# The second mixer's input, value and output products made as three products of rounded parts and remainders, with four heads' norm moved into retention

## The diff under test

Each of the 32 weight slots is rounded to fp32r by ScalarE (`high`) and the remainder is left in the ring by VectorE (`low`); the normed inputs and the merged heads get the same two parts. Each float32 product becomes three fp32r products: rounded by rounded, remainder of the weight by rounded, rounded by remainder of the input. To make room, the tables' sources come in five loads, the tables are computed one part per slot beside the products, and the context's norm comes after the first unit. The rotations follow two units later, not one. The norm of the four attention heads moves into the steps of retention, into banks 0 and 1.

```diff
+        x_high = over("x_high2", [P, KD, S], arena_at)
+        c_high = over("c_high", [P, KD, NC_], rv_at)
+        h_low = over("h_low", [P, KD, NT], hT_at)
+        ring_low = over("ring_low2", [P, RING2, SLOT], ring_at)
+        in_high = over("in_high", [P, 2, SLOT], mixed_at)
+        out_high = over("out_high", [P, 4, SLOT], arena_at + 2048 * 4)
+        mixed_high = over("mixed_high2", [P, 2 * AH, S], Fx_at)
+        mixed_low = over("mixed_low2", [P, 2 * AH, S], mixed_at)
+
+        def weight_high(j):
+            return in_high[:, j % 2, :] if j < WO0 else out_high[:, j % 4, :]
...
-                pe.wait_ge(s["ctx_add"], KD - 1)
+                def context_norm():
+                    pe.wait_ge(s["ctx_add"], KD - 1)
+                    norm_columns(nc, s, bank, one, sqc, NC_ // P, 8).then_inc(s["norm_sum"], 1)
+                    norm_rows(pe, nc, s, bank, ident, 1, hr, CH, 5)
+                    pe.wait_ge(s["norm_rec"], 1)
+                    norm_rows(pe, nc, s, bank, ident, 2, hcr, NC_ // P, 3)
...
-                    w = slot(sl)
+                    slot(sl)
+                    wh, wl, b = weight_high(sl), ring_low[:, sl % RING2, :], bank[u % 2][:, 0:n]
+                    hh = x_high if a == NC_ else c_high
+                    pe.wait_ge(s["w_high_a"], sl + 1)
                     for k in range(KD):
                         if u == 0:
                             pe.wait_ge(s["h_ready"], k + 1)
                         if u == CTX_UNIT:
                             pe.wait_ge(s["h_ready"], KD + k + 1)
-                        last = mm(bank[u % 2][:, 0:n], w[:, k * P:(k + 1) * P], hT[:, k, a:a + n], start=(k == 0),
-                                  stop=(k == KD - 1))
+                        first = mm(b, wh[:, k * P:(k + 1) * P], hh[:, k, 0:n], start=(k == 0), stop=False)
                         if k == 0:
-                            release(last)
+                            release(first)
+                    pe.wait_ge(s["w_low_v"], sl + 1)
+                    for k in range(KD):
+                        mm(b, wl[:, k * P:(k + 1) * P], hh[:, k, 0:n], start=False, stop=False)
+                    for k in range(KD):
+                        if u == 0:
+                            pe.wait_ge(s["h_low_v"], k + 1)
+                        if u == CTX_UNIT:
+                            pe.wait_ge(s["h_low_v"], KD + k + 1)
+                        last = mm(b, wh[:, k * P:(k + 1) * P], h_low[:, k, a:a + n], start=False, stop=(k == KD - 1))
                     last.then_inc(s["proj_mm"], 1)
                     if u + 1 == UP or UNITS[u + 1][0] != sl:
                         held.append(sl)
+                    if u == 0:
+                        context_norm()
                     for n_r in range(len(ROPES)):
-                        if rope_unit(n_r) == u - 1:
+                        if rope_unit(n_r) == u - 2:
...
+                                first = mm(bank[2 + t], hh, wh[:, cols], start=(k == 0), stop=False)
                                 if kk == 0:
-                                    release(last)
+                                    release(first)
+                                mm(bank[2 + t], hh, wl[:, cols], start=False, stop=False)
+                                last = mm(bank[2 + t], h_low[:, k, t * P:(t + 1) * P], wh[:, cols], start=False,
...
+                def head_columns(first):
+                    for h in range(first, first + AH):
+                        pe.wait_ge(s["sq_a"], h + 1)
+                        for c in range(CH):
+                            last = mm(bank[7][:, 4 * h + c:4 * h + c + 1], hT[:, h, c * P:(c + 1) * P], one, start=True, stop=True)
+                    last.then_inc(s["hsum_mm"], 1)
+
+                def head_row(h):
+                    pe.wait_ge(s["hsum_v"], 1 + h // AH)
+                    if h % AH >= 2:
+
+                        pe.wait_ge(s["head_v"], h - 1 if h - 2 < AH else AH + 2 * (h - 2 - AH) + 1)
+                    elif h == 0:
+                        pe.wait_ge(s["att_v"], AH)
+                    elif h == AH:
+                        pe.wait_ge(s["head_v"], AH)
+                    for c in range(CH):
+                        last = mm(bank[h % 2][:, c * P:(c + 1) * P], rnn[:, 4 * h + c:4 * h + c + 1].to_broadcast([P, P]),
+                                  ident, start=True, stop=True)
+                    last.then_inc(s["hrow_mm"], 1)
...
+                    if n == 5:
+                        pe.wait_ge(s["at_a"], 2 * len(ITEMS))
+                        head_columns(0)
+                    if n in (8, 10, 12, 14):
+                        head_row((n - 8) // 2)
...
+                for o in range(KD):
+                    if o == 0:
+                        pe.wait_ge(s["head_v"], AH + 2 * (AH - 2) + 1)
+                    elif o == 1:
+                        pe.wait_ge(s["head_v"], AH + 2 * (AH - 1) + 1)
                     else:
-                        pe.wait_ge(s["att_v"], 2 * AH)
-                    for c in range(CH):
-                        last = mm(bank[2 + h % 2][:, c * P:(c + 1) * P], rnn[:, 4 * h + c:4 * h + c + 1].to_broadcast([P, P]),
-                                  ident, start=True, stop=True)
-                    last.then_inc(s["hrow_mm"], 1)
-                for o in range(KD):
-                    if o >= 2:
                         pe.wait_ge(s["x_done"], o - 1)
-                    w = slot(WO0 + o)
+                    slot(WO0 + o)
+                    wh, wl = weight_high(WO0 + o), ring_low[:, o % RING2, :]
+                    pe.wait_ge(s["w_high_a"], WO0 + o + 1)
+                    pe.wait_ge(s["w_low_v"], WO0 + o + 1)
                     for k in range(KD):
                         if o == 0:
-                            pe.wait_ge(s["head_v"], k + 1 if k < AH else AH + 2 * (k - AH + 1))
-                        last = mm(bank[o % 2], w[:, k * P:(k + 1) * P], mixed[:, k, :], start=(k == 0), stop=(k == KD - 1))
+                            pe.wait_ge(s["m_high_a"], k + 1)
+                        first = mm(bank[o % 2], wh[:, k * P:(k + 1) * P], mixed_high[:, k, :], start=(k == 0), stop=False)
                         if k == 0:
-                            release(last)
+                            release(first)
+                        mm(bank[o % 2], wl[:, k * P:(k + 1) * P], mixed_high[:, k, :], start=False, stop=False)
+                        if o or k < AH:
+                            if o == 0:
+                                pe.wait_ge(s["m_low_v"], k + 1)
+                            last = mm(bank[o % 2], wh[:, k * P:(k + 1) * P], mixed_low[:, k, :], start=False, stop=(k == KD - 1))
...
+                def high(j):
+                    act.wait_ge(w_ready[j % RING2], 16 * (j // RING2 + 1))
+                    if WO0 <= j < WO0 + 4:
+                        act.wait_ge(s["pv_mm"], AH)
+                    elif j >= WO0:
+                        act.wait_ge(s["slot_used"], j - 3)
+                    elif j >= 2:
+                        act.wait_ge(s["slot_used"], j - 1)
+                    af(weight_high(j), ring[:, j % RING2, :], ACT.Copy).then_inc(s["w_high_a"], 1)
+
+                high(0)
+                for k in range(KD):
+                    act.wait_ge(s["h_scaled"], k + 1)
+                    act.wait_ge(s["mods"], 5)
+                    af(x_high[:, k, :], XS(k), ACT.Identity, bias=mod[:, M_SHIFT1 + k, 0:1]).then_inc(s["h_ready"], 1)
...
+                def low(j):
+                    dve.wait_ge(s["w_high_a"], j + 1)
+                    v.tensor_tensor(ring_low[:, j % RING2, :], ring[:, j % RING2, :], weight_high(j), ALU.subtract
+                                    ).then_inc(s["w_low_v"], 1)
+
+                low(0)
                 for k in range(KD):
...
+                    dve.wait_ge(s["h_ready"], k + 1)
+                    v.scalar_tensor_tensor(h_low[:, k, NC_:NT], XS(k), mod[:, M_SHIFT1 + k, 0:1], x_high[:, k, :], ALU.add,
+                                           ALU.subtract).then_inc(s["h_low_v"], 1)
+                low(1)
...
+                for j in range(WO0):
+                    if j == RV0 - 1:
+                        evict_rows(0)
+                    if j == 0:
+                        context()
+                    if j + 2 < WO0:
+                        low(j + 2)
+                    if j == 0:
+                        context_low()
+                    if j in (1, 2):
+                        dve.wait_ge(s["norm_row"], 3)
+                        residual(j - 1)
+                    if j == 4:
+                        soft()
+                    for n in range(len(ROPES)):
+                        if (DQ0, DK0, RK0, RQ0)[("q", "k", "rk", "rq").index(ROPES[n][0])] + ROPES[n][1] == j - 1:
+                            rope_v(n)
+                    if j >= TABLE0:
+                        table(j - TABLE0)
+                evict_rows(1)
...
+                    if n == 7:
```

(159 more changed lines are left out.)

149 lines of the change are left out of this document (69 added, 80 removed).

## What the kernel has to compute

```python
def hybrid_layer_2(...):
    hx = modulate(rmsnorm_2(x, norm1_g), sh1, sc1)
    hc = modulate(rmsnorm_2(xc, norm1_g), csh1, csc1)
    dq_x, dk_x, dv_x, rq_x, rk_x, rv_x, rg_x = project_heads(hx, w_in)   # p = h @ w_in, split
    dq_c, dk_c, dv_c, rq_c, rk_c, rv_c, rg_c = project_heads(hc, w_in)
    ...
    att_x = lax.map(lambda qb: diff_attend(qb, k_all, v_all, lam), q_blocks)
    ...
    ret_c, ret_x = bidir_retention(rq_c, rk_c, rv_c, rq_x, rk_x, rv_x, logg_f, logg_b)
    y_x = mixer_merge(att_x, ret_x, rg_x, lam_init, dattn_norm_g, ret_norm_g, w_out)
    x = x + g1[:, None] * y_x
    ...

def mixer_merge(att, ret, gate, lam_init, dattn_norm_g, ret_norm_g, w_out):
    bn, t = att.shape[:2]
    a = (rmsnorm_2(att, dattn_norm_g) * (1 - lam_init)).reshape(bn, t, A_V)
    r = jax.nn.silu(gate) * rmsnorm_2(ret, ret_norm_g).reshape(bn, t, R_V)
    return jnp.concatenate([a, r], axis=-1) @ w_out
```

## Baseline

| what | time |
|---|---|
| median of three runs | 2742.74 us |
| profiled execution; its span | 2740.04 us; 2738.2 us |
| TensorE, VectorE, ScalarE busy over the span | 91%, 52%, 39% |
| 1400 to 1542 us, input products: TensorE, VectorE, ScalarE busy; granted clock | 142.0, 37.4, 23.2 us; 0.99 |
| 1542 to 1625 us, value products: the same | 82.6, 22.3, 15.6 us; 1.00 in both parts read |
| 1794 to 1849 us, output products: the same | 54.8, 10.5, 4.4 us; 1.00 |
| last retention product ends; first output product starts | about 1773.3; 1793.72 us |
| 64 and 64 records of head sums and head rows after retention, busy | 9.8 and 10.0 us |
| ScalarE copy 128x1024 to fp32r, mean of one, in the experts | 1060 ns |
| VectorE subtraction 128x1024 to fp32r, mean of one, in the experts | 1225 ns |

### Its profile

One profiled execution on the slowest core, in us unless ns is written; L12 is line 12 of the kernel. 1 busy time (PEld: TensorE's weight loads), 2 busy tenths in 40 slices (PEclk: granted clock), 3 DMA queues, 4 the chain that ended last, 5 costly groups with the idle time before them and its releaser, 6 DMA issues. The chain is left out here.

```text
span 2738.2 us, 31365 instructions
## 1 busy us (share of the span) xinstructions
PE 2478.7 (91%) x10462; PEld 1721.7 (63%) x10462; DVE 1416.6 (52%) x2344; ACT 1060.0 (39%) x1702; POOL 341.5 (12%) x352
## 2 busy tenths in 40 slices
PE   4798999999579899999969998996899999999985
PEld 3688976457468897645735444354576667667654
DVE  4676523443467652444342227324766666666646
ACT  3521344322252134432220205101266676667650
POOL 0000001210000000111000000000133334334320
PEclk9899999999689999999979999996999999999998
DMA  4122213102212231310231110012699999999957
GB/s 175 54 101 93 102 53 123 39 31 85 102 47 100 93 108 46 125 37 31 89 128 46 62 39 1 0 39 85 236 346 358 357 354 347 358 357 356 363 192 270
DMA packets 87949, 405.85 MB, mean 148 GB/s; under 512 B 18689, under 2 KB 22913, under 8 KB 69249
## 3 DMA queue, kind: packets, MB, share of 16 engines
q1 hardware_dynamic: 67968, 370.82, 36.9%
q0 software_dynamic: 19872, 33.60, 3.3%
HBM read 399.11 MB, written 46.14 MB: 163 GB/s over the span
## 5 line engine op out<-in xcount | busy, mean ns | idle before, releaser
L2534 DVE TENSOR_TENSOR weights_low<-expert_weights,weights_high 128x1024 fp32r<-128x1024 f32 x272 | 327.6, 1225 | 159.1 <-ACT weights_high L2286 158.8
L2286 ACT ACTIVATE weights_high<-expert_weights 128x1024 fp32r<-128x1024 f32 x272 | 288.0, 1060 | 124.4 <-PE ps L2179 103.9
L421 PE MATMUL bank<-x_high,half_high 128*128 128x512 f32 x608 | 254.4, 418 | 22.0 <-ACT x_high L736 12.5
L442 PE MATMUL bank<-mixed_high,half_high 128*128 128x512 f32 x608 | 248.5, 413 | 1.6 <-DVE mixed_high L964 1.6
L2200 PE MATMUL ps<-expert_weights,gT 128*128 128x512 f32 x544 | 246.1, 595 | 1.5 <-ACT gT L2302 1.5
L424 PE MATMUL bank<-x_high,ring_low 128*128 128x512 f32 x608 | 247.0, 406 | 0.0
L2177 PE MATMUL ps<-weights_high,xb_parts 128*128 128x512 f32 x544 | 243.0, 447 | 3.1 <-DVE xb_parts L2540 3.1
L2178 PE MATMUL ps<-weights_low,xb_parts 128*128 128x512 f32 x544 | 216.1, 397 | 0.0
L2179 PE MATMUL ps<-weights_high,xb_parts 128*128 128x512 f32 x544 | 216.1, 397 | 0.0
L972 DVE TENSOR_TENSOR ring_low<-ring,half_high 128x512 fp32r<-128x512 f32 x152 | 101.8, 689 | 162.8 <-ACT half_high L747 161.9
L2364 POOL COPY toki<-tok_all 128x1 int32 (+1 forms) x70 | 82.0, 1172 | 674.2 <-DVE tok_all L2529 669.1
(11 more groups left out here) (475 smaller groups left out, 4389.7 us busy)
## 6 DMA issues: line engine op xcount, KB each, us to landing
expert_weights<-in_expert_up SPq DMA_DIRECT2D x68, 2048.0 KB, 11.8
ring<-in_stream SPq DMA_DIRECT2D x160, 512.0 KB, 3.5
expert_weights<-in_expert_down SPq DMA_DIRECT2D x68, 1024.0 KB, 7.2
lat<-in_ada SPq DMA_DIRECT2D x48, 512.0 KB, 4.6
expert_weights<-expert_rows SPq DMA_DIRECT2D x8, 2048.0 KB, 20.0
xT<-x_kept SPq DMA_DIRECT2D x2, 2048.0 KB, 7.8
x_kept<-xT SPq DMA_DIRECT2D x8, 512.0 KB, 3.9
expert_weights<-in_stream SPq DMA_DIRECT2D x6, 512.0 KB, 5.8
```

What stands on the lines that cost most here:

```text
L421: ins = mm(b, weight_high(i, k), x_high[:, k, :], start=(k == 0), stop=False)
L442: last = mm(b[:], wh, x_low[:, k, :], start=False, stop=(k == KD - 1))
L2286: af(hup[:, cols], wup[:, u % UN, cols], ACT.Copy).then_inc(s["hup_a"], 1)
L2534: v.tensor_tensor(lup[:, u % UN, cols], wup[:, u % UN, cols], hup[:, cols], ALU.subtract).then_inc(s["lup_v"], 1)
```

## Expected

The prediction took TensorE to set the pace where the change acts: 46 (full products) + 2 (narrow) - 4 (start) - 2 (tail) = 42 us removed, so 2701 us, range 2690 to 2714.

## On the chip

New time over old: 0.9861, so faster.

The changed kernel took 2703.21 us (median of four runs, 2698.57 to 2707.13) against 2742.2 us before: 39.0 us less, a ratio of 0.9861 with an interval of 0.9846 to 0.9875. Of the two profiled executions, before's took 2740.04 us and the changed kernel's 2707.13 us, the longest of its four; its span is 2705.3 us.

A forecast was written before the change was run, and what follows sets the result against it.

The forecast's parts named there:

- Full products: Input, value and output stages: three rounded products take 0.70 us, removing 0.16 us from each of 288, about 46 us.
- The narrow ones: 48 narrow input products: three starts of 0.13 us, 0.39 against 0.45 us each, another 2 to 3 us removed.
- TensorE sets the pace and the splitting is off the path: Changed stages: copy (1.06 us) and subtraction (1.2 us) per slot, two slots ahead, nearly all hidden behind TensorE's 5.6 us.
- The loss in the input stage: Mixer start: first unit runs as h's remainders are made, context's sums follow; 2 to 5 us lost, 4 in the sum.
- the other side: ScalarE's order falls behind, 24 slots wait some 2 us each, retention slows; near 2750 us; slower by over 0.2%: 0.03.
- The moved norm: Four heads' norm moves some 9 us of TensorE work from behind retention into it, TensorE pacing there too; counted as nothing.
- The longer tail: Behind retention: remainders of the last heads lengthen the tail by a microsecond or two, 2 us in the sum.

## Looking back

### Why the prediction was right, and where a step of it missed

The prediction was 42 us less, 2701 us; measured were 39.0 us less, 2703.21 us. The main cause of the outcome is TensorE's price of a product. A float32 product of 128 rows by 512 columns took 0.86 us before, and three fp32r products that replace it start 0.233 us apart, 0.70 us together. With the change's new order, its moved norm and its copies, but float32 products, the kernel took 2740.1 us, as much as before beside it (2740.77 us), so the products are what made it faster. "FP8 and Floating Point Precision" of the Trainium skill (TensorE Precision Notes) says that a true float32 product makes four passes through the array; the pitches here, 0.86 against 0.233 us, are 3.7 to 1, near to that.

- **Full products, 46 us expected: right where nothing else was waited for.** The value stage became 15.1 us shorter for 96 products and the output stage 10.7 us for 64, where 0.16 us each make 15.4 and 10.2. A unit of eight input products fell from 6.9 to 5.56 us. The narrow ones, 2 to 3 us expected, gave 3.5 (a rotation with its unit of eight took 3.73 us instead of 4.31, six times). One unit of the 288 products, 1.3 us, gave nothing, as it ended in a wait for the context's norm.
- **TensorE sets the pace and the splitting is off the path: right but for the input stage.** With each of 32 VectorE subtractions made twice, 39 us more work, the kernel took 10.3 us more, 7.9 of them in the input stage of the profiled execution and none in another stage. With one of three value products left out it took 17.8 us less and that stage 20.1 of a possible 22.4.
- **The loss in the input stage, 4 us expected at its start: too small, and in another place.** The second unit was forecast 1 to 3 us later than before. It started 29.5 us after the mixer's first sums (1410.95 - 1381.46), against 29.7 before (1408.05 - 1378.39), so nothing was lost up to there. But its first eight products ran at a granted clock of 0.58, which cost 1.2 us (3.11 us instead of 1.86), and TensorE then waited 3.1 us for a rotation held up on VectorE by the decay's small operations, and twice 1.7 us for rounded weights or their remainder while ScalarE changed tables between Silu and Exp (1.28 us a load). The waits are 6.5 us, and the input stage became 15.0 us shorter where the terms for it (20.5 + 2 to 3 - 4) made about 19. The table changes had been named as the mechanism of the other side, at 2 us for each of 24 slots; they were met at two.
- **The moved norm, nothing expected: this step failed.** It was counted as the same TensorE work in another place. The stage of retention and norms became 3.7 us longer in the profiled execution of the changed kernel, and 12.1 us longer (82.8 against 70.7) in a second one, the slowest of its four. The sixteen column sums, made in one block of 3.6 us between two retention steps, were followed by a stretch at a granted clock of 0.50, in which retention's products started 2.0 us apart instead of 1.05. With that norm put back behind retention the products ran at full clock again and the stage took 73.7 us; with the norm left in retention and only its sums made one head at a time in four steps, the stretch was gone, the stage took 67.6 us, and the kernel 2696.42 us against 2707.81 us for the changed kernel beside it. So the move has two effects that the prediction did not have: at full clock it shortens the stage by some 6 us (67.6 against 73.7), and the stretch at half clock takes 7 us (74.4) or 15 us (82.8) back. That the two nearly cancel in the first profiled execution, so that a term of nothing came out near, is luck. "TensorE: Matmul & The Clock Gate" of the Trainium skill (What's actually happening) says that the gate is set by how busy the array has recently been. The profile's rows do not show it here, as they record TensorE as busy all through the block; they show that the placing of the same sums decides.
- **The longer tail, 2 us expected: about right.** With the norm of all heads behind retention, as before, but with remainders, the stage was 3.0 us longer than before the change (73.7 against 70.7). In the changed kernel itself this term was not measured alone.

The range of 2690 to 2714 us held. Between the two profiled executions the mixer gained 36.1 us: the value and output stages gave what their products make, the input stage some 4 us less than its terms, the stage of retention and norms lost 3.7 instead of 2, and attention, which the change does not touch, took 1.1 more.

### What to carry to other kernels

Where a float32 product paces a stage, three fp32r products of rounded parts and remainders are worth 0.16 us for each 128 x 512 product, provided that two other engines have a copy of 1.06 us and a subtraction of 1.22 us per 128 x 1024 weights to spare, ahead of need. When their lists are merged with other work, look at what they do between two weights: a pair of table changes or a chain of small operations is what TensorE then waits for. Work moved into a busy stretch is not neutral for being the same work. Here very narrow products were better spread among wide ones than put between them in a block (67.6 against 74.4 us and more for the stage), and the granted clock of the stretch behind them is the row to look at.

### What the runs showed of the hardware that was not expected

A block of sixteen float32 sums with one column each (32 records, 3.6 us, TensorE recorded busy, the clock at 1.00 ahead of it) was followed by the lower level, 1.2 GHz, in all five profiled executions that had it inside retention. The granted clock fell 0.5 to 0.7 us after the block's end. Retention's score products spanned 61.3 us in four of the five and 69.4 us in the fifth, against 47.8 us before the change. With four such sums in each of four places they spanned 54.4 us at a clock of 1.00 throughout. A block of thirty-two such sums behind retention, 9.8 us long, also met the fall, some 4 us after its start and without a gap in TensorE's records: the clock was 0.50 from 1777.5 to 1787.5 us before the change, and from 1746.0 to 1756.0 us with the norm put back. How long the stretch lasts was not the same in two executions of one kernel, about 14 and about 31 us, and why was not tried.
